# Keys and queries split into a rounded and a low part as they leave PSUM, with the sample's value row ahead of the values

## The chip, the cores and the metric

The program runs on the 8 cores of one Trainium2 chip. The cores exchange nothing: each one computes its own 256 prompt rows and one sample row. The metric is the device time of the slowest core in microseconds (us); the kernel before took 843.38 us, the median of three runs (838.48 to 843.79).

## The reference, cut to what matters

One decoder layer: an adaLN-modulated RMSNorm, one input projection, two parallel head groups, an output projection, and a SwiGLU FFN. The change touches the projection and the attention.

```python
h = _rmsnorm(x, g_pre_mix) * (1.0 + sc_m) + sh_m
z = jnp.einsum('btd,de->bte', h, w_in)
q, k, v, xr, gr = jnp.split(z, SPLITS, axis=-1)
...
def _diff_attend(q, k, v, q_pos, k_pos, lam):
    s = jnp.einsum('bqhcd,bkhcd->bhcqk', q, k, preferred_element_type=jnp.float32) * (D_HEAD_QK ** -0.5)
    dist = (q_pos[:, None] - k_pos[None, :]).astype(jnp.float32)
    bias = -_alibi_slopes()[:, None, None] * dist
    s = jnp.where(dist >= 0, s + bias[:, None], -jnp.inf)
    p = jax.nn.softmax(s, axis=-1)
    p = p[:, :, 0] - lam * p[:, :, 1]
    return jnp.einsum('bhqk,bkhd->bqhd', p.astype(v.dtype), v)
```

The prompt has 2048 rows of 1024, the attention 4 heads with 2 halves of 64 for keys and queries and 128 for values. The other head group is a width-4 convolution and an RG-LRU recurrence. A sample token per core attends to 512 cached keys and to itself.

## The kernel before, in words

There are three stages, each a block of its own with a barrier of all engines at its end: the projection, the attention and the channel mixing.

**Split products.** TensorE multiplies in a rounded format. To keep precision, each operand a is split into a rounded part (ScalarE copies a into the rounded type) and a low part (a minus the rounded part, on VectorE or GpSimd), and a product is three matmuls. For the scores the kernel stacks the two parts of the keys on the partitions: rows 0 to 63 of `k_st` hold the rounded half of a head's keys, rows 64 to 127 the low part, and the queries stand twice, so that two matmuls do (`q_hi`, then `q_lo`).

**Projection.** A core computes keys and values of all 2048 rows that it may see, in 8 groups g of 256 columns. `TILES` is the order of the output tiles: in each group 4 of the recurrence (`x`), 4 of the keys (`k`, one for each head) and 2 of the values (`v`); the last group has also 4 gates (`g`), 4 queries (`q`) and one `s` of two rows, which holds the sample's value row. TensorE goes through this list over three PSUM banks, ScalarE evacuates each tile in the same order (`evac`, L502). Keys go to HBM scratch `kz` unsplit, one store for each head and group (L530), and values to `vz`. GpSimd sums squares for the norm of the next group (`sum_squares`), VectorE does the convolution, the scan and the low parts of h and of weights. SyncE's queue loads weights and x.

**From projection to attention.** Behind its loads SyncE's queue holds: the first distance tile `dist[0]`; the keys of head 0 from `kz` into `kraw`, which is the weight buffer `raw`; the queries of head 0 (an SBUF-to-SBUF copy that shifts partitions); the small outputs; and the keys of head 1. ScalarE rounds the keys of a head with two `round_k` (L144, 128x2048 each), VectorE or GpSimd subtracts with `low_k` (L151, 64x2048). `kraw` holds one head, so keys of head h+1 are loaded when head h is split. In ScalarE's program the two `round_k` of head 1 stand between the evacuations of `v` 0 and `v` 1. The sample's row `s` is the last tile; TensorE turns it (L451) and ScalarE reads it (L658) before the barrier.

**Attention.** Eight steps s (4 heads, 2 query tiles `qt` of 128 rows). In a step TensorE makes four score pieces `score(s, u)` of 128x1024 in PSUM (u: half and key half), VectorE adds slope times distance and finds the maximum (`reduce`, L1190; it needs `dist[qt]`), ScalarE exponentiates (`exps`, L1119), VectorE combines the two halves (`combine`, L1203), TensorE turns the result (`turn`, L1028), ScalarE copies it (`copies`, L1128), and TensorE multiplies by the values one head later (`weigh`, L1040). VectorE's order is: the four reduces of step s+1, then combine(s). `low_q` (L136) stands among the reduces, `round_k` for heads 2 and 3 in ScalarE's steps by the table `ROUND_K_AT`, and `low_k` of heads 1 to 3 in GpSimd's program, between the steps of the sample's attention: gather of the cached keys (L973), product with the query (L980), a tree of six sums (L988). `dist[1]`, the second distance tile, is the first transfer that SyncE's queue issues in the attention (L928).

Of the kernel before, what the change touches and what calls it, by code (L numbers as in the profile page):

```python
# [8 lines left out]
F32 = mybir.dt.float32  # L9
F32R = mybir.dt.float32r  # L10
I32 = mybir.dt.int32
ALU = mybir.AluOpType
# [65 lines left out]


K_STORES = 16 * (NH * NG // 2 + NH // 2)  # L80
# [28 lines left out]
def load_q(e, mods, h):  # L109

    for c in range(2):
        for part in range(2):
            e.dma_start(mods["qraw"][DH * part:DH * (part + 1), c, :], mods["q"][DH * c:DH * (c + 1), h, 0:OWN]
                        ).then_inc(mods["q_in"], 16)


def load_k(e, mods, io, h, *halves):

    for c in halves:
        if h:  # L120
            e.wait_ge(mods["k_split"], 2 * (h - 1) + c + 1)
        for part in range(2):
            e.dma_start(mods["kraw"][DH * part:DH * (part + 1), c, :], io["kz"][h, DH * c:DH * (c + 1), :]
                        ).then_inc(mods["k_in"][c], 16)


def round_q(act, mods, h, to):

    act.wait_ge(mods["q_in"], 16 * 4 * (h + 1))
    act.activation(to[:], mods["qraw"], ACT.Copy, scale=SCALE / SLOPE[h]).then_inc(mods["q_rounded"], 1)  # L130


def low_q(dve, mods, h, hi, lo):

    dve.wait_ge(mods["q_rounded"], h + 1)
    dve.scalar_tensor_tensor(out=lo[:], in0=mods["qraw"], scalar=SCALE / SLOPE[h], in1=hi[:].bitcast(F32),  # L136
                             op0=ALU.mult, op1=ALU.subtract).then_inc(mods["q_split"], 1)


def round_k(act, mods, h, *halves):  # L140

    for c in halves:
        act.wait_ge(mods["k_in"][c], 16 * 2 * (h + 1))
        act.activation(mods["k_st"][h % 2][:, c, :], mods["kraw"][:, c, :], ACT.Copy).then_inc(mods["k_rounded"], 1)  # L144


def low_k(e, mods, h, *halves):
    for c in halves:
        e.wait_ge(mods["k_rounded"], 2 * h + c + 1)
        k_st, kraw = mods["k_st"][h % 2], mods["kraw"]  # L150
        e.tensor_tensor(k_st[DH:P, c, :], kraw[DH:P, c, :], k_st[DH:P, c, :].bitcast(F32), ALU.subtract  # L151
                        ).then_inc(mods["k_split"], 1)


def projection(nc, mods, io):

    with ExitStack() as ctx:  # L157
# [9 lines left out]
        w_v, w_lo = buf("w_v", [P, NW - 2 * LT, PIECE], F32R), buf("w_lo", [P, NW, PIECE], F32R)  # L167
# [7 lines left out]
        kout, vout = mods["kout"], buf("vout", [P, 2, NH * P])  # L175
# [13 lines left out]
        def w_hi(s):  # L189
            return mods["w_hi"][s // LT][:, s % LT, :] if s < 2 * LT else w_v[:, s - 2 * LT, :]  # L190
        proj = [bank(f"proj{i}") for i in range(PB)]
# [39 lines left out]
        def _(sy):  # L231
# [37 lines left out]
            sy.dma_start(mods["dist"][0], io["dist"][:, 0, :]).then_inc(d_in, 16)  # L269
            for i in range(2):  # L270
# [1567 lines left out]
```

## Time and profile before

| what | us |
|---|---|
| median of three runs | 843.38 |
| the profiled execution, span of its slowest core (core 5) | 838.5 |
| projection of core 5, to its last matmul | 443.2 |
| from there to the first score | 14.8 |
| attention, first score to the barrier | 118.0 |
| channel mixing | 262.5 |
| TensorE busy | 722.9 (86%) |
| VectorE busy | 399.5 (48%) |
| ScalarE busy | 402.0 (48%) |
| GpSimd busy | 325.6 (39%) |

The busy shares are means over the whole span. TensorE is nearly always busy in the second part of the projection and in the channel mixing, so the places where another engine or a transfer sets the pace have to be looked for by stages. The granted clock is 1.00 for most of the span and 0.50, its lower level, in stretches behind an idle TensorE.

### The profile page before, as it was taken

What the parts mean: (1) busy time and instruction counts of PE and PEld (TensorE: products, weight loads), DVE (VectorE), ACT (ScalarE), POOL (GpSimd) and SP (SyncE); (2) the same over time, 40 slices, a digit from 0 to 9 for tenths busy, and PEclk for the clock granted to TensorE, in tenths of its full rate; (3) what the DMA queues carried; (4) which work ended last, traced back from release to release, by engine and by line L of the source; (5) the groups of instructions that cost most, each with busy time, mean ns of one, the idle gap of its engine ahead of it and who ended that gap; (6) DMA issues with size and microseconds to landing.
All of it is one profiled execution on the core that took longest, in us unless ns stands there. A gap on an engine that the chain in (4) does not pass through costs nothing. (4 is left out here: it accounts for less than half of the span.)

```text
span 838.5 us, 13102 instructions; the slowest of 8 cores (823.7 to 838.5 us)
## 1 busy us (share of the span) xinstructions
PE 722.9 (86%) x5449; PEld 661.8 (79%) x5449; DVE 399.5 (48%) x530; ACT 402.0 (48%) x656; POOL 325.6 (39%) x175
## 2 busy tenths in 40 slices
PE   1678897969999999998993678799949999999994
PEld 0368797868989898988981456688949999999994
DVE  0435666381828191929470799963471222220003
ACT  0253553625655555563742655555663444444421
POOL 1235012142121304004001485323555888887842
PEclk9999998989999999999996898898988999999998
DMA  7856350505050505015668966064953556655301
GB/s 207 255 170 204 133 171 30 170 14 182 20 183 20 182 27 176 26 39 136 166 63 118 228 160 160 3 200 159 313 231 93 182 178 183 180 167 159 118 2 50
DMA packets 55725, 114.45 MB, mean 136 GB/s; under 512 B 9201, under 2 KB 32497, under 8 KB 54386
## 3 DMA queue, kind: packets, MB, share of 16 engines
q1 hardware_dynamic: 44898, 101.80, 42.3%
q10 hardware_dynamic: 10128, 9.72, 4.0%
q0 software_dynamic: 640, 2.10, 0.8%
q8 instruction: 43, 0.70, 0.4%
q14 instruction: 16, 0.13, 0.1%
HBM read 102.03 MB, written 10.52 MB: 134 GB/s over the span
## 5 line engine op out<-in xcount | busy, mean ns | idle before, releaser
L1421 PE MATMUL c_tile<-sb_h_hi,sb_w_hi 128*128 128x258 f32 x416 | 121.3, 291 | 8.0 <-DVE sb_h_lo L1655 7.5
L1421 PE MATMUL c_tile<-sb_h_lo,sb_w_hi 128*128 128x258 f32 x416 | 119.1, 286 | 0.0
L314 POOL TENSOR_TENSOR a_sq<-sb_x 128x1024 f32<-128x1024 f32 (+1 forms) x16 | 31.5, 1971 | 220.8 <-DMA sb_x<-xT 189.5
L1354 POOL TENSOR_TENSOR sb_w_o_lo<-sb_raw,sb_w_hi 128x1024 fp32r<-128x1024 f32 (+1 forms) x34 | 80.7, 2383 | 33.3 <-ACT sb_w_hi L1514 33.2
L403 PE MATMUL a_proj<-a_h_hi,sb_w_hi 128*128 128x256 f32 (+1 forms) x320 | 93.3, 292 | 0.0
L403 PE MATMUL a_proj<-a_h_hi,a_w_lo 128*128 128x256 f32 (+1 forms) x320 | 91.7, 287 | 0.0
L403 PE MATMUL a_proj<-a_h_lo,sb_w_hi 128*128 128x256 f32 (+1 forms) x320 | 91.7, 286 | 0.0
L1354 POOL TENSOR_TENSOR c_w_lo<-c_raw,sb_w_hi 128x1024 fp32r<-128x1024 f32 (+1 forms) x33 | 78.5, 2394 | 24.6 <-ACT sb_w_hi L1514 24.6
L1421 PEld LDWEIGHTS c_tile<-sb_h_hi,sb_w_hi 128*128 128x128 f32 x416 | 79.9, 192 | 9.5 <-DVE sb_h_lo L1655 7.6
L403 PE MATMUL a_proj<-sb_h_hi,sb_w_hi 128*128 128x256 f32 x256 | 77.4, 302 | 8.5 <-DVE sb_h_lo L780 3.8
L1421 PEld LDWEIGHTS c_tile<-sb_h_lo,sb_w_hi 128*128 128x128 f32 x416 | 80.4, 193 | 0.2
L403 PE MATMUL a_proj<-sb_h_hi,a_w_lo 128*128 128x256 f32 x256 | 76.1, 297 | 0.0
L403 PE MATMUL a_proj<-sb_h_lo,sb_w_hi 128*128 128x256 f32 x256 | 75.7, 296 | 0.0
L1421 PE MATMUL c_tile<-sb_h_hi,sb_w_o_lo 128*128 128x258 f32 x224 | 64.4, 287 | 0.0
L403 PEld LDWEIGHTS a_proj<-a_h_lo,sb_w_hi 128*128 128x128 f32 x320 | 62.3, 195 | 0.4
L403 PEld LDWEIGHTS a_proj<-a_h_hi,sb_w_hi 128*128 128x128 f32 x320 | 62.0, 194 | 0.7 <-ACT a_gr L518 0.2
L403 PEld LDWEIGHTS a_proj<-a_h_hi,a_w_lo 128*128 128x128 f32 x320 | 62.1, 194 | 0.0
L403 PEld LDWEIGHTS a_proj<-sb_h_hi,sb_w_hi 128*128 128x128 f32 x256 | 52.5, 205 | 9.6 <-DVE sb_h_lo L780 4.1
L151 POOL TENSOR_TENSOR sb_w_hi<-sb_raw,sb_w_hi 64x2048 fp32r<-64x2048 f32 x6 | 27.6, 4617 | 83.4 <-POOLq L157 66.4
L1675 DVE TENSOR_TENSOR c_ft<-c_sg,c_tile 128x258 f32<-128x258 f32 x22 | 9.3, 424 | 98.8 <-PE c_tile L1421 98.8
L1421 PE MATMUL c_tile<-sb_h_hi,c_w_lo 128*128 128x258 f32 x192 | 54.2, 282 | 0.0
L403 PEld LDWEIGHTS a_proj<-sb_h_lo,sb_w_hi 128*128 128x128 f32 x256 | 52.6, 206 | 0.3
(273 smaller groups left out, 1933.4 us busy)
## 6 DMA issues: line engine op xcount, KB each, us to landing
sb_raw<-w_ada SPq DMA_DIRECT2D x40, 512.0 KB, 9.5
sb_raw<-w_in SPq DMA_DIRECT2D x20, 512.0 KB, 7.7
sb_x<-xT SPq DMA_DIRECT2D x9, 1024.0 KB, 10.5
sb_raw<-kz SPq DMA_DIRECT2D x16, 512.0 KB, 9.2
sb_raw<-w_gate SPq DMA_DIRECT2D x12, 512.0 KB, 4.0
sb_raw<-w_up SPq DMA_DIRECT2D x12, 512.0 KB, 4.3
c_raw<-w_gate SPq DMA_DIRECT2D x10, 512.0 KB, 4.0
c_raw<-w_up SPq DMA_DIRECT2D x10, 512.0 KB, 4.8
```

Of the source, the lines that this page charges most:

```text
L151: e.tensor_tensor(k_st[DH:P, c, :], kraw[DH:P, c, :], k_st[DH:P, c, :].bitcast(F32), ALU.subtract).then_inc(mods["k_split"], 1)
L314: link(pool.tensor_tensor(sq[:, :, 0:W], xh, xh, ALU.mult))
L403: mm = pe.matmul(o, a, b, start=k == t == 0, stop=k == KT - 1 and t == 2)
L1354: return e.tensor_tensor(w_lo(n)[:, 0:size(n)], raw(n), w_hi(n)[:, 0:size(n)].bitcast(F32), ALU.subtract)
L1421: mm = pe.matmul(to[:, 0:W9], a[:, f], b[:, k, :], start=first and k == ks[0] and t == 0, stop=last and k == ks[-1] and t == 2)
L1675: dve.tensor_tensor(ft[:, f % 2, :], sg[:, f % 2, :], B[t % CB][:, 0:W9], ALU.mult).then_inc(gated, 1)
```

## The change

1. `evac` of a key tile writes the sum twice, `kout` (float) and `k_hi` (rounded); GpSimd subtracts the two into `k_lo` (128x256, 4 in each group, behind the sum of squares of the next group). `kz` has two planes, and a group is stored by two transfers of four heads. `evac` of a query tile writes `q_sb` and the scaled rounded query, and VectorE subtracts behind its last scan.
2. The attention loads keys and queries ready: `load_k` brings both planes straight into `k_st` (the weight buffers `w_hi`), `load_q` both parts of the queries into `q_st`. `round_k`, `low_k`, `round_q`, `low_q`, `kraw`, `qraw` and `ROUND_K_AT` are gone.
3. The tile `s` stands ahead of the two `v`; its turn comes behind `v` 0, ScalarE's read of it behind that tile's evacuation.
4. SyncE's queue: queries of heads 0 and 1 and keys of head 1 stand behind the small outputs, at the end of the projection. In the attention the values of head 0 follow `dist[1]`, then the sample's rows, the values of head 1 and the four `w_o` pieces, and then, for heads 2 and 3, queries, keys and values, each behind a wait.
5. The scratch for descriptors of software DMAs is set to 4096 bytes.

```diff
-    TILES += [(_g, "v", i) for i in range(OWN // P)]
     if _g == LASTG:
         TILES += [(_g, "s", 0)]
+    TILES += [(_g, "v", i) for i in range(OWN // P)]
...
+    for t in range(2):
+        for c in range(2):
+            for part in range(2):
+                e.dma_start(mods["q_st"][h % 2][DH * part:DH * (part + 1), t, c, :].bitcast(F32),
+                            mods["q_own"][t][DH * c:DH * (c + 1), h, :].bitcast(F32)).then_inc(mods["q_in"][h], 16)
...
+        for t in range(2):
+            e.dma_start(mods["k_st"][h % 2][DH * t:DH * (t + 1), c, :].bitcast(F32), io["kz"][t, h, DH * c:DH * (c + 1), :]
+                        ).then_inc(mods["k_in"][h], 16)
...
+            sy.wait_ge(k_hi_out, 16 * NG)
+            sy.wait_ge(k_lo_out, 16 * NG)
+            sy.wait_ge(tile_done, TILE_AT[LASTG, "g", LT - 1] + 1)
+            load_k(sy, mods, io, 0)
...
-            load_k(sy, mods, io, 1, 0, 1)
+            for h in range(2):
+                sy.wait_ge(q_split, h + 1)
+                load_q(sy, mods, h)
+            sy.wait_ge(tile_done, TILE_AT[LASTG, "q", NH - 1] + 1)
+            load_k(sy, mods, io, 1)
...
+                for i in range(NH):
+                    pool.wait_ge(evacuated, TILE_AT[g, "k", i] + 1)
+                    pool.tensor_tensor(k_lo[:, i, 0:W], kout[:, i, 0:W], k_hi[:, i, 0:W].bitcast(F32), ALU.subtract
+                                       ).then_inc(k_split, 1)
             for g in range(1, NG):
                 sum_squares(g)
+                low_k(g - 1)
...
-                    ins = act.activation(kout[:, i % 2, 0:W], src[:, 0:W], ACT.Copy)
+                    act.activation(kout[:, i, 0:W], src[:, 0:W], ACT.Copy)
+                    ins = act.activation(k_hi[:, i, 0:W], src[:, 0:W], ACT.Copy)
...
                     if last and (kind, i) == ("v", 0):
-                        round_k(act, mods, 1, 0, 1)
+                        act.wait_ge(sample_turned, 1)
+                        act.activation(mods["v_new"][:], nps[:, 0:SCOL * NH].rearrange("p (h s) -> p h s", s=SCOL)[:, :, 0],
+                                       ACT.Copy).then_inc(banks_read, 1)
...
             load_v(1)
-            load_k(sy, mods, io, 3, 0, 1)
-            sy.wait_ge(q_split, 3)
-            load_q(sy, mods, 3)
-            for h in range(2, NH):
-                load_v(h)
-
-            sy.wait_ge(k_split, 2 * NH)
             for n in range(RR):
                 sy.dma_start(mods["raw"][:, n, :], io["w_o"][n]).then_inc(mods["c_raw_in"][n], 16)
+            for h in range(2, NH):
+
+                sy.wait_ge(scored, 4 * QT * (h - 1))
+                load_q(sy, mods, h)
+                load_k(sy, mods, io, h)
+                load_v(h)
...
-            low_k(pool, mods, 1, 0, 1)
...
-            low_k(pool, mods, 2, 0)
...
-            low_k(pool, mods, 2, 1)
...
-            low_k(pool, mods, 3, 0, 1)
...
-                pe.wait_ge(q_split, h + 1)
-                pe.wait_ge(k_split, 2 * h + c + 1)
+                pe.wait_ge(q_in[h], 16 * 8)
+                pe.wait_ge(k_in[h], 16 * 4)
```

SyncE's program from `dist[0]` to the first transfers of the attention, before (`kz` are the keys' scratch, `sb_q` the queries, `a_vout` the values):

```order
L269 DMA sb_x<-dist 128x2048
L123 DMA sb_raw<-kz 64x2048 x4
L113 DMA sb_kout<-sb_q 64x256 x4
L277 DMA conv_kept<-state_conv 16x64
L279 DMA conv_new<-a_cnew 128x16
L281 DMA h_prompt<-a_hlast 128x4
L282 DMA h_sample<-a_hsamp 128x4
L123 DMA sb_raw<-kz 64x2048 x4
L285 DMA v_own<-a_vout 128x1024
L286 DMA v_new<-a_rows 1x512
```

And now, on to the values of head 0 (`sb_h_hi` and `sb_h_lo` hold the split queries):

```order
L119 DMA sb_w_hi<-kz 64x2048 x4
...
L253 DMA h_sample<-a_hsamp 128x4
L111 DMA sb_w_lo_q<-sb_h_hi 64x256 x4
L111 DMA sb_w_lo_q<-sb_h_lo 64x256 x4
L111 DMA sb_w_lo_q<-sb_h_hi 64x256 x4
L111 DMA sb_w_lo_q<-sb_h_lo 64x256 x4
L119 DMA sb_w_hi<-kz 64x2048 x4
L260 DMA v_own<-a_vout 128x1024
...
L920 DMA b_dist<-dist 128x2048
L918 DMA b_v<-vz 128x16x128
```

The 16 query transfers now stand between the small outputs and the keys of head 1, and these stand ahead of `dist[1]` in the same queue.

ScalarE's program at the end of the projection, before, from the row of the last query to the end of the block:

```order
L648 DMA q_row<-sb_q 128x4x1
L650 DMA k_row<-sb_k_new 128x4x1
L653 ACT_TABLE_LOAD
L653 ACTIVATE sb_y_mix<-sb_y_mix 128x1032
L130 ACTIVATE sb_h_hi<-sb_kout 128x512
L656 ACTIVATE sb_h_hi<-sb_y_mix 128x1032
L524 ACTIVATE a_vout<-a_proj 128x512
L535 DMA vz<-a_vout 128x512
L144 ACTIVATE sb_w_hi<-sb_raw 128x2048 x2
L524 ACTIVATE a_vout<-a_proj 128x512
L535 DMA vz<-a_vout 128x512
L526 ACTIVATE a_rows<-a_proj 2x512
```

And now:

```order
L652 ACTIVATE sb_h_hi<-sb_y_mix 128x1032
L523 ACTIVATE a_rows<-a_proj 2x512
L521 ACTIVATE a_vout<-a_proj 128x512
L537 DMA vz<-a_vout 128x512
L641 ACTIVATE sb_v_new<-a_norm 128x4
L521 ACTIVATE a_vout<-a_proj 128x512
L537 DMA vz<-a_vout 128x512
```

The two roundings of head 1's keys between the values are gone, and the sample's row is read before them.

GpSimd's program in the attention, before (`b_kp` are the cached keys and values of the sample), up to the second gather:

```order
L151 TENSOR_TENSOR sb_w_hi<-sb_raw,sb_w_hi 64x2048 x3
L973 DMA b_kp<-cache_k,sb_page_rows 128x512 x4
L980 TENSOR_TENSOR b_kp<-b_kp,b_qb 128x2560
L151 TENSOR_TENSOR sb_w_hi<-sb_raw,sb_w_hi 64x2048
L988 TENSOR_TENSOR b_kp<-b_kp 128x40x32
...
L973 DMA b_kp<-cache_v,sb_page_rows 128x512 x4
L151 TENSOR_TENSOR sb_w_hi<-sb_raw,sb_w_hi 64x2048 x2
```

And now:

```order
L953 DMA b_kp<-cache_k,sb_page_rows 128x512 x4
L957 TENSOR_TENSOR b_kp<-b_kp,b_qb 128x2560
L963 TENSOR_TENSOR b_kp<-b_kp 128x40x32
...
L953 DMA b_kp<-cache_v,sb_page_rows 128x512 x4
```

The six subtractions of keys have left it; product and tree now follow each other.

## Rows read from the trace of the kernel before

**Rows 1.** Spans and granted clocks of two of the eight cores.
```profile
core 1: 823.7 us, clock 0.963
...
core 5: 838.5 us, clock 0.950
```
**Rows 2.** Stages of core 5: length, busy PE, PEld, DVE, ACT, POOL, clock, DMA share, GB/s.
```profile
0.00:443.20 443.20, 389.72 (x3000) 353.12 (x3000) 238.40 (x315) 215.14 (x366) 93.07 (x72) 0.97 0.43 123
443.20:458.00 14.80, 0.58 (x4) 0.51 (x5) 0.13 (x1) 5.06 (x5) 0.14 (x1) 0.62 0.67 84
...
466.30:555.30 89.00, 67.61 (x301) 52.62 (x301) 77.25 (x105) 54.36 (x67) 41.47 (x20) 0.88 0.61 156
555.30:576.00 20.70, 18.89 (x140) 17.70 (x140) 8.38 (x16) 9.56 (x16) 9.72 (x5) 0.93 0.10 23
576.00:838.50 262.50, 238.30 (x1984) 232.65 (x1984) 70.33 (x90) 115.76 (x203) 172.92 (x77) 0.96 0.51 161
```
**Rows 3.** Timeline (start, duration, engine, line, tiles), core 5, projection's end.
```profile
426.11 3.53 SPq L123 DMA_DIRECT2D sb_raw<-kz  x4
...
453.15 1.91 ACT L144 ACTIVATE sb_w_hi<-sb_raw 128x2048 fp32r<-128x2048 f32 x1 [4.85 <-DMA sb_raw<-kz]
...
457.22 0.17 ACT L658 ACTIVATE sb_v_new<-a_norm 128x4 f32<-128x4 f32 x1 [0.67 <-PE a_norm L451]
...
456.60 0.58 PE L451 MATMUL a_norm<-sb_ident,a_rows 2*128 2x2 f32 x4 [13.43 <-ACT a_rows L526]
```
**Rows 4.** DMA issues (count, KB each, us to landing), core 5, from 405, from 425.
```profile
sb_raw<-kz SPq DMA_DIRECT2D x4, 512.0 KB, 7.5
...
sb_raw<-kz SPq DMA_DIRECT2D x4, 512.0 KB, 20.7
...
k_row<-sb_k_new ACTq DMA_DIRECT2D x1, 2.0 KB, 27.6
```
**Rows 5.** The second distance tile on cores 5 and 1; a stretch of key loads.
```profile
b_dist<-dist SPq DMA_DIRECT2D x1, 1024.0 KB, 8.4
...
b_dist<-dist SPq DMA_DIRECT2D x1, 1024.0 KB, 13.0
...
453.55 1.23 DVE L1190 CUSTOM_DVE_ANT_0 b_s<-b_score,b_dist 128x1024 f32<-128x1024 f32 x1 [5.17 <-DMA b_dist<-dist]
...
410.00:415.00 5.00, 5.00 (x43) 5.00 (x43) 1.29 (x2) 4.92 (x9) 0.00 (x0) 1.00 1.02 223
```
**Rows 6.** Timeline of VectorE in the attention, core 5.
```profile
482.77 1.23 DVE L1190 CUSTOM_DVE_ANT_0 sb_s_last<-b_score,sb_x 128x1024 f32<-128x1024 f32 x1 [4.91 <-PE b_score L1017]
...
491.30 5.83 DVE L136 SCALAR_TENSOR_TENSOR sb_h_lo<-sb_kout,sb_h_hi 128x512 fp32r<-128x512 f32 x1
...
501.62 6.46 DVE L1203 SCALAR_TENSOR_TENSOR sb_s_last<-sb_s_last,b_ratio 128x1024 f32<-128x1024 f32 x2
...
524.89 2.96 DVE L1199 SCALAR_TENSOR_TENSOR b_ratio<-b_sums,b_rec,sb_neglam 128x1 f32<-128x1 f32 x1
527.88 6.75 DVE L1203 SCALAR_TENSOR_TENSOR b_s<-b_s,b_ratio 128x1024 f32<-128x1024 f32 x2
...
542.11 2.48 DVE L1203 SCALAR_TENSOR_TENSOR sb_s_last<-sb_s_last,b_ratio 128x1024 f32<-128x1024 f32 x2
```
**Rows 7.** Timeline of GpSimd in the attention, core 5.
```profile
490.93 5.66 POOL L980 TENSOR_TENSOR b_kp<-b_kp,b_qb 128x2560 f32<-128x2560 f32 x1 [2.71 <-DMA b_kp<-cache_k,sb_page_rows]
...
501.65 8.51 POOL L988 TENSOR_TENSOR b_kp<-b_kp 128x1280 f32<-128x1280 f32 x6
...
523.28 9.07 POOL L151 TENSOR_TENSOR sb_w_hi<-sb_raw,sb_w_hi 64x2048 fp32r<-64x2048 f32 x2 [6.00 <-ACT sb_w_hi L144]
```
**Rows 8.** Timeline, TensorE: the product with head 0's values, core 5.
```profile
512.78 3.61 PE L1040 MATMUL b_o<-b_p_t,b_v 128*128 128x256 f32 x16
```
**Rows 9.** Timeline of the early projection: TensorE's longest wait, a key's evacuation, core 5.
```profile
176.55 1.22 PE L356 MATMUL a_norm<-a_ssum,sb_ones 128*128 128x256 f32 x2 [7.82 <-POOL a_ssum L323]
...
184.80 0.39 ACT L516 ACTIVATE sb_kout<-a_proj 128x256 f32<-128x256 f32 x1 [2.39 <-PE a_proj L403]
```

More of the change, by code:

```diff
@@ L77 @@
 RAW_W = {"x": 0, "k": LT, "g": NW, "q": NW + LT}
-K_STORES = 16 * (NH * NG // 2 + NH // 2)
 def width(g):
@@ L109, in load_q, with load_k @@
 def load_q(e, mods, h):
-    for c in range(2):
[L112 to L152, printed above, removed]
+    for t in range(2):
[3 more added lines that the diff above has]
+                            mods["q_own"][t][DH * c:DH * (c + 1), h, :].bitcast(F32)).then_inc(mods["q_in"][h], 16)
+def load_k(e, mods, io, h):
+    for c in range(2):
+        for t in range(2):
+            e.dma_start(mods["k_st"][h % 2][DH * t:DH * (t + 1), c, :].bitcast(F32), io["kz"][t, h, DH * c:DH * (c + 1), :]
+                        ).then_inc(mods["k_in"][h], 16)
 def projection(nc, mods, io):
@@ L440, in _ @@
                         tile(n)
+                    if g == LASTG and (kind, i) == ("v", 0):
+                        pe.wait_ge(evacuated, TILE_AT[g, "s", 0] + 1)
+                        pe.wait_ge(rooted, NG)
+                        for h in range(NH):
+                            mm = pe.transpose(nps[:, SCOL * h:SCOL * (h + 1)], v_row[:, h * P:(h + 1) * P],
+                                              mods["ident"][0:SCOL, 0:SCOL])
+                        mm.then_inc(sample_turned, 1)
                     if (kind, i) == norm_at(g) and g < LASTG:
@@ L841, in _ @@
             scan(LASTG)
+            for h in range(NH):
+                dve.wait_ge(evacuated, TILE_AT[LASTG, "q", h] + 1)
+                dve.scalar_tensor_tensor(out=mods["q_own"][1][:, h, :], in0=q_sb[:, h, 0:OWN], scalar=SCALE / SLOPE[h],
+                                         in1=mods["q_own"][0][:, h, :].bitcast(F32), op0=ALU.mult, op1=ALU.subtract
+                                         ).then_inc(q_split, 1)
             dve.wait_ge(col_read, ADA_LAST // QUAD)
@@ L902, in attention @@
         o_mix, ident, ones = mods["o_mix"], mods["ident"], mods["ones"]
+        TB, OB = [bank(f"turn{i}") for i in range(2)], bank("o")
         SB = [bank(f"score{i}", WIDE) for i in range(2)]
-        TB = [bank(f"turn{i}") for i in range(2)]
-        OB, AUX = bank("o"), bank("aux")
+        AUX = bank("aux")
         SA = slice(OWN, OWN + P)
-        d_in, q_in, k_split = mods["d_in"], mods["q_in"], mods["k_split"]
+        d_in, q_in, k_in = mods["d_in"], mods["q_in"], mods["k_in"]
         v_in = [sem(f"v_in{i}") for i in range(2)]
-        q_split = mods["q_split"]
         scored, reduced, expd, combined, turned, copied, weighed = (
@@ L1015, in score @@
                     k0 = WIDE * ck + CUT * t
[L1016 to L1017 removed]
+                    for i in range(2):
+                        mm = pe.matmul(SB[r % 2][:, CUT * t:CUT * (t + 1)], q_st[h % 2][:, i, c, qt * P:(qt + 1) * P],
                                        k_st[h % 2][:, c, k0:k0 + CUT], start=i == 0, stop=i == 1)
@@ L1257, in _ @@
                             sample(0)
-                        if u == 1 and s and not odd and h + 1 < NH:
-                            low_q(dve, mods, h + 1, q_hi[(h + 1) % 2], q_lo[(h + 1) % 2])
-                if s == 0:
-                    low_q(dve, mods, 1, q_hi[1], q_lo[1])
                 combine(s)
```

144 lines of the change are left out of this document (61 added, 83 removed).

## Prediction

> **What bounds the kernel now.** I read the list of cores first. Core 5 has the longest span, 838.5 us, and core 1 the shortest, 823.7, at nearly the same clock [rows 1], so I follow core 5. The profiled execution is thus 4.9 below the median of 843.4; the sum is made against 838.5, and 4.9 is added at its end.
>
> Then the windows by stage [rows 2]. To 443.2 TensorE is busy 389.7 us; the channel mixing, 262.5 long with 238.3 busy, isn't touched. Between them lie two stretches in which TensorE isn't the bound: 14.8 us up to the first score, with 0.58 us of matmuls in it, and the attention from VectorE's first use of the second distance tile (466.3) to its last combine (555.3), 89.0 us with VectorE busy 77.25 and TensorE 67.6. The first is a wait, the second is VectorE's pace. The last part (20.7 us, TensorE busy 18.9) stays.
>
> The timeline of the first stretch [rows 3]: the key load of head 1 is issued at 426.11; ScalarE's second rounding of it begins at 453.15 after waiting 4.85, and the sample's row behind it lets TensorE go at 456.60 after 13.43 idle. That load landed in 20.7 us where the one from 405 took 7.5, while `k_row`, 2 KB, took 27.6 [rows 4]. ScalarE stood in a slow transfer, and behind it in its program stood the last evacuations.
>
> Last, the timelines in the attention. VectorE waits 4.91 for a score at 482.77, has a 5.83 `low_q` at 491.30, a combine of 6.46 at 501.62, and at 524.89 and 527.88 a 2.96 and a 6.75, where the combine at 542.11 has 2.48 [rows 6]. Each of the stretched ones lies beside a GpSimd instruction: the product 490.93 to 496.59, the tree from 501.65, two `low_k` from 523.28 [rows 7].
>
> **The change, part by part.**
>
> *Projection.* Each key tile has a second write by ScalarE, 0.39 by its like [rows 9], 32 in all; it replaces a store issued per tile by two per group, so I take 0. GpSimd gets 4 subtractions a group behind the sum of squares. The longest early wait of TensorE, 7.82 at 176.55, is for that sum [rows 9], so what delays it counts: the new 0.5 MB store per group beside the load of x. Lower bound 0 (later groups are bound by TensorE, whose waits there are short: 389.7 of 443.2 busy in all). Upper bound 4.6: 0.5 MB at 223 GB/s [rows 5] is 2.3 us, in two groups. I take 1.5, nearer the lower, since only the first groups wait.
>
> *Projection to attention.* No rounding stands before the last evacuations, and `s` is no longer last. Behind the last matmul (443.2) come one evacuation of 512 columns (about 0.8, twice the 0.39 of 256), a barrier and the first score; the step from L658 (457.22+0.17) to the first score at 458.0 took 0.6 [rows 2, 3]. I allow 2.6 in all: first score at 445.8, 12.2 earlier. These 12.2 are not the gain. The next thing needed is `dist[1]`, issued at the barrier, for the fifth reduce. Before it was issued at 457.83, landed in 8.4, at 466.2, and VectorE used it at 466.3: just in time. Core 1 went early, its `dist[1]` took 13.0 and VectorE waited 5.17 for it [rows 5]. So the distance is late next. Now it also stands behind 16 query transfers (1 MB) and the keys of head 1 (2 MB), whose issues follow the split of the last query, at about 426: sixteen at some 0.6, four at 0.88 (3.53 / 4 [rows 3]), until 439.5. At the 84 GB/s of that stretch [rows 2] some 0.8 of the keys' 2 MB have moved by 445.8, and 1.2 are left. Landing: 445.8 + 10.5 (between 8.4 and 13.0) + 1.2 MB at 223 GB/s [rows 5], 5 us = 461.5. Against 466.3 that is **-4.8**. Bounds: -12 (it hides behind the four reduces of the first step, 8.3 from the first score to 466.3), and +4 (13.0 behind the whole 2 MB at 223 GB/s, 9.4, and 2 for queries that crawl: 470).
>
> The row shows the later transfer of a loaded queue landing later (13.0 against 8.4). The Trainium skill, page "DMA: Bandwidth & Descriptors", section "Two DMAs through the same engine are not ordered", states that within one queue descriptors start in order though they may overlap; by that the distance starts only when the keys have started, and the 5 us are charged in full; were they served side by side, the distance would take about 13.0 and land at 458.8.
>
> *Attention, what goes.* The 4.91 at 482.77 was TensorE waiting for head 2's rounding, which waited for its load: -4.5, as 0.4 returns by TensorE's own pace. `low_q` at 491.30: -5.8. At 524.89 and 527.88: 2.96 - 0.2 (one column) and 6.75 - 2.48, 7.0, of which I leave 0.7 to TensorE, -6.3. ScalarE's own roundings (1.91 each [rows 3]) weren't the bound. Against it 0.6 for TensorE at half clock after a wait (the product at 512.78 took 3.61, 225 ns for each 256 columns [rows 8], against some 1.8 at full). Sum **-16.0**: 89.0 becomes 73.0, with VectorE busy 77.25 - 5.8 - 6.3 = 65 of it, so VectorE remains the pace, and TensorE's 67.6, less in full clock, is no floor above it. Bounds -19 and -8 (if the stretch moves to other combines).
>
> *What GpSimd does now.* With `low_k` gone its product (5.66) and tree (8.51) fall together, on a combine each. The tree's stretch (6.46 against 2.48) is there before and after; the product's, which fell on `low_q`, now falls on a combine: **+1.5**, bounds 0 (it lies beside reduces, which read PSUM) and 5.7 (its whole length). The row shows `low_q`, some 0.6 by its size (a quarter of the combine's 2.48), ending at 497.13, right behind the product's end at 496.59 [rows 6, 7]. The Trainium skill, page "SBUF — State Buffer", section "Who interferes with whom", says that a VectorE instruction with two SBUF inputs and a GpSimd one that reads SBUF exclude each other for the whole instruction; by that the sum would have 3 to 5.7 in place of 1.5. That rule speaks against the change's gain, since the combines are such instructions.
>
> *New waits.* SyncE's queue issues queries, keys and values of head 2 behind the scores of head 0, far ahead: 2 to 3 MB at 223 GB/s by about 488, needed then: **0**, bound +3. For head 3 it first stands in `load_v(2)`, whose buffer comes free only when head 0 is weighed (512.78+3.61 = 516.4 before). From there 8 query and 4 key issues at up to 0.88 each (3.53 for four [rows 3]) are some 9 us, and 7.5 to landing [rows 4]: 16.5. TensorE needs them for the scores of step 6, by the order of the program some 11 us behind that product (a step has about 10 us of VectorE). **+5.5**, bounds 0 (issues at half that) and +8. Queued behind the waiting SyncE are only these loads and the values of head 3; whoever waits is TensorE, then VectorE. GpSimd's gathers with smaller scratch: 0, bound +6 in the sample's step (its wait for a gather was 2.71 [rows 7]); a single row hides behind VectorE's ten.
>
> *Sum.* 1.5 - 4.8 - 16.0 + 1.5 + 0 + 5.5 = -12.3, so 826.2 in an execution like the profiled one and **831** for the median.
>
> **The rivals.**
>
> *Transfers in time.* `dist[1]` lands by 454 (cores before had 8.4) and head 3's keys make it. For it: 223 GB/s at share 1.02 is quick for 2 MB. Against it: no row has a distance landing within 8.3 of its issue. 1.5 - 12 - 16.0 + 1.5 = -25: **818**.
>
> *The queue takes it back.* The distance lands at 470 (+4) and head 3's keys are 8 late, the rest as forecast: 1.5 + 4 - 16.0 + 1.5 + 8 = -1.0: **842**. For it the 20.7 and 27.6 of [rows 4], and the queue-order rule above, which would make every late key a late distance.
>
> *Slower.* One mechanism: key loads in the attention take the 20.7 of [rows 4] and not 7.5. Then head 3's keys are 5.5 + 13.2 = 18.7 late, head 2's about 13.2 - 7 = 6 (a step's slack), and the distance 4.5 later than taken: -12.3 + 13.2 + 6 + 4.5 = +11.4: **855**. It decides from a landing of about 16 us on. Against it: the 20.7 lay beside the small stores of `k_row`, whose like isn't in the attention, and the attention has 156 GB/s at a share of 0.61 [rows 2], room for more.
>
> *The change does not do what it says.* The gap stays, because what the barrier waits for is a transfer that still crawls (`k_row` landed only at about 455, 27.6 after its issue [rows 4]) and not ScalarE's program. Against it: core 1 issued its distance at 440.43 [rows 5]. Then the -16.0 and the +5.5 remain and the -4.8 falls away, 836; I count it within the third case.
>
> **How the numbers follow.** My forecast (-6 to -20) 0.46, transfers in time 0.16, the queue takes it back (-6 to +2) 0.25, slower 0.13. About 1% (8.4 us) is what a measurement of this kernel can tell from no change. Faster by over 1%: 0.40 of the first and all of the second, and a little of the third's edge, 0.58; slower 0.10 of the last; same the remaining 0.32. The range holds the first case, the upper part of the second and the third: 815 (leaving half of the second out) to 845 (leaving the last out); the likeliest alone is 823 to 837.
>
> **What would show it.** TensorE's gap at the end of the projection about 2.6, no 13.43 wait at its turn; the fifth reduce waiting for `dist[1]`, first at about 461; no wait at the third step's first reduce; a score of head 3 waiting for `k_in` some 5 us behind SyncE's last key issue; combines of 6 us only under product and tree. Wrong: a distance landing after 470 or before 455, a key load of head 2 or 3 above 16 us, TensorE waits in the early groups longer by more than 3, or a slower projection as such.

## The result, and the profile after

The changed kernel took 847.36 us, the median of 20 runs (839.87 to 875.89), against 841.72 for the kernel before in the same comparison. The ratio is 1.0054, with an interval of 1.0029 to 1.0079: slower by half a per cent. The prediction was 831 in a range of 815 to 845, with "faster" as the likeliest. A median here is of all executions, while a ratio leaves out those in which the cores of one die were held at a lower clock or that came out over 1.5% above the fastest, so a ratio need not follow from the medians beside it.

The spans and clocks, to hold against [rows 1]:

```profile
core 1: 836.2 us, clock 0.943
...
core 5: 845.6 us, clock 0.945
```

The windows of core 5 with the borders that answer to [rows 2]: last projection matmul, first score, first use of the second distance tile, start of the last combine, end of the attention.

```profile
0.00:450.30 450.30, 387.01 (x3004) 348.77 (x3004) 246.51 (x316) 220.41 (x401) 137.40 (x104) 0.97 0.47 128
450.30:455.70 5.40, 0.04 (x1) 0.00 (x0) 0.15 (x1) 0.60 (x1) 0.00 (x0) 0.72 0.86 136
455.70:470.50 14.80, 8.31 (x24) 5.28 (x24) 4.98 (x9) 4.20 (x4) 0.00 (x0) 0.73 0.95 288
470.50:561.10 90.60, 64.73 (x297) 50.45 (x298) 57.38 (x100) 43.68 (x58) 19.69 (x15) 0.85 0.64 165
561.10:581.60 20.50, 18.68 (x140) 17.46 (x140) 8.38 (x17) 9.59 (x16) 9.69 (x5) 0.94 0.00 1
581.60:845.60 264.00, 238.88 (x1984) 233.06 (x1984) 72.04 (x90) 115.92 (x202) 173.40 (x77) 0.96 0.51 160
```

The gap of 14.8 us is 5.4. In the fourth line VectorE is busy 57.4 where it was 77.25 and where I had forecast 65: the work that the change takes away is gone, and on this core GpSimd's product and tree fell into a wait and stretched nothing. But the line is 90.6 long where it was 89.0: VectorE waits now. Its four long waits:

```profile
457.93 1.23 DVE L1154 CUSTOM_DVE_ANT_0 b_s<-b_score,sb_x 128x1024 f32<-128x1024 f32 x1 [5.51 <-PE b_score L993]
...
470.48 1.23 DVE L1154 CUSTOM_DVE_ANT_0 b_s<-b_score,b_dist 128x1024 f32<-128x1024 f32 x1 [7.03 <-DMA b_dist<-dist]
...
508.44 1.23 DVE L1154 CUSTOM_DVE_ANT_0 b_s<-b_score,sb_x 128x1024 f32<-128x1024 f32 x1 [11.85 <-PE b_score L993]
...
539.88 1.22 DVE L1154 CUSTOM_DVE_ANT_0 b_s<-b_score,sb_x 128x1024 f32<-128x1024 f32 x1 [10.39 <-PE b_score L993]
```

They are the first score (its queries landed late), the second distance tile, the first score of head 2 and that of head 3. What released each stands in the timeline of SyncE's queue:

```profile
452.23 0.37 SPq L920 DMA_DIRECT2D b_dist<-dist  x1
466.46 0.38 SPq L918 DMA_DIRECT2D b_v<-vz  x1
...
472.05 9.49 SPq L932 DMA_DIRECT2D sb_raw<-w_o  x4
481.58 2.93 SPq L111 DMA_DIRECT2D sb_w_lo_q<-sb_h_hi  x4
...
487.30 2.80 SPq L119 DMA_DIRECT2D sb_w_hi<-kz  x4
518.13 0.38 SPq L918 DMA_DIRECT2D b_v<-vz  x1
...
525.29 2.45 SPq L119 DMA_DIRECT2D sb_w_hi<-kz  x4
```

Three things hold the queue. Between 452.23 and 466.46 it waits for the last store of values, which took 15.4 us to land. Then four `w_o` pieces take 9.49 us to issue (6.93 of them for the first piece alone), ahead of head 2's queries and keys, which are all issued only at 490.1. And head 3's stand behind the values of head 2, until 518.

Why everything that was issued between 434 and 450 was late shows in the DMA view of 440 to 445 (first the packets by size; then by queue: packets, MB, share of the engines; q10 is ScalarE's) and two windows:

```profile
DMA packets 924, 0.27 MB, mean 54 GB/s; under 512 B 662, under 2 KB 924, under 8 KB 924
...
q1 hardware_dynamic: 321, 0.27, 117.2%
q10 hardware_dynamic: 603, 0.00, 13.9%
```

```profile
435.00:440.00 5.00, 5.00 (x24) 2.55 (x22) 3.80 (x4) 2.27 (x2) 0.00 (x0) 1.00 1.99 11
445.00:450.00 5.00, 5.00 (x24) 3.99 (x22) 0.00 (x0) 0.17 (x1) 0.00 (x0) 1.00 1.09 15
```

603 of 924 packets belong to ScalarE's queue and carry nothing that shows in MB. By their size they are `q_row` and `k_row`, 2 KB each in elements of 4 bytes. While they last the engines are counted full and move 11 and 15 GB/s. The kernel before has such a stretch too, right behind its own two stores, which it issued at 427:

```profile
430.00:435.00 5.00, 5.00 (x24) 4.05 (x23) 3.35 (x4) 2.63 (x4) 0.00 (x0) 1.00 0.91 41
```

One profile follows one core of one run, and cores differ by ten us in when they start. So for all kernels I took the same stages from the timelines of all eight cores; the table gives the mean over the cores, in us. Groups 0 to 6 go from ScalarE's second value evacuation of group 0 to that of group 6, the last group from there to the last projection matmul, the gap to the first score, the attention to the end of the last combine, and the rest is all behind it. What lies ahead of that first evacuation, some 112 us, is not in the table.

| kernel | groups 0-6 | last group | gap | attention | gap + attention | rest |
|---|---|---|---|---|---|---|
| before | 256.4 | 69.9 | 11.7 | 101.1 | 112.9 | 280.5 |
| changed | 257.1 | 73.2 | 3.0 | 108.5 | 111.5 | 281.8 |
| x1_dist_early | 258.1 | 72.9 | 3.3 | 109.1 | 112.4 | 281.1 |
| x2_h2_first | 259.3 | 72.4 | 3.1 | 105.3 | 108.4 | 280.8 |
| x3_h3_first | 257.4 | 72.8 | 2.2 | 97.6 | 99.9 | 284.8 |
| x4_all | 257.1 | 72.7 | 4.2 | 90.9 | 95.1 | 281.4 |
| r1_rows | 257.7 | 72.7 | 2.2 | 99.6 | 101.9 | 281.2 |
| r2_all_rows | 257.5 | 73.2 | 2.2 | 83.1 | 85.3 | 281.1 |
| r3_nolow | 257.0 | 70.5 | 3.4 | 112.8 | 116.2 | 281.8 |
| r4_before_rows | 256.8 | 70.1 | 2.2 | 98.2 | 100.3 | 281.4 |
| f1_best | 259.8 | 70.6 | 2.2 | 83.0 | 85.3 | 280.8 |
| f2_before_scratch | 256.5 | 70.3 | 13.1 | 101.2 | 114.3 | 281.1 |

The change in one line: the gap gave back 8.7 us, the attention took 7.4 of it, the last group cost 3.3, and 2 are spread over the rest.

Two cautions. In the profile of x3_h3_first cores 6 and 7 have a granted clock of 0.918 and 0.926 where the others have 0.94 to 0.96, which lengthens its rest to 284.8. And r3_nolow, whose edit touches nothing in the attention, has 116.2 for gap and attention where the changed kernel has 111.5, so a difference of a few us in that column says little by itself while the transfers are late; the waits of the single cores say more.

### The profile page after: what moved, and what is told of

Same layout as the page of the kernel before. It is cut to its first block and busy times, and to the rows that moved or that the text cites. A ratio compares the mean times of both kernels' runs of the same rounds, so it can differ in the third digit from the quotient of the medians.

```text
span 845.6 us, 13119 instructions; the slowest of 8 cores (826.4 to 845.6 us)
## 1 busy us (share of the span) xinstructions
PE 717.6 (85%) x5449; PEld 655.0 (77%) x5449; DVE 389.4 (46%) x528; ACT 394.4 (47%) x680; POOL 340.2 (40%) x201
## 5 line engine op out<-in xcount | busy, mean ns | idle before, releaser
L389 PE MATMUL a_proj<-a_h_lo,sb_w_hi 128*128 128x256 f32 (+1 forms) x320 | 90.6, 283 | 0.0
L1381 PEld LDWEIGHTS c_tile<-sb_h_hi,sb_w_hi 128*128 128x128 f32 x416 | 79.6, 191 | 10.9 <-DVE sb_h_lo L1615 7.6
L389 PE MATMUL a_proj<-sb_h_hi,sb_w_hi 128*128 128x256 f32 x256 | 75.5, 295 | 12.4 <-DVE sb_h_lo L774 6.9
L310 POOL TENSOR_TENSOR sb_q<-a_kout,a_k_hi 128x256 f32<-128x256 f32 (+1 forms) x32 | 36.1, 1137 | 97.1 <-ACT a_k_hi L510 97.0
L389 PE MATMUL a_proj<-sb_h_lo,sb_w_hi 128*128 128x256 f32 x256 | 73.9, 289 | 0.0
L993 PE MATMUL b_score<-sb_w_hi,sb_w_lo_q 128*128 128x512 f32 x128 | 42.0, 475 | 34.5 <-issue 20.4
L389 PE MATMUL a_proj<-a_h_hi,a_w_lo 128*128 128x256 f32 (+1 forms) x240 | 67.7, 282 | 0.0
L993 PEld LDWEIGHTS b_score<-sb_w_hi,sb_w_lo_q 128*128 128x128 f32 x128 | 27.4, 228 | 45.6 <-issue 40.3
L389 PEld LDWEIGHTS a_proj<-sb_h_hi,sb_w_hi 128*128 128x128 f32 x256 | 50.5, 197 | 13.7 <-DVE sb_h_lo L774 7.1
L389 PE MATMUL a_proj<-sb_h_hi,a_w_lo 128*128 128x256 f32 x192 | 55.5, 289 | 0.0
```

The source lines that it names most:

```text
L310: pool.tensor_tensor(k_lo[:, i, 0:W], kout[:, i, 0:W], k_hi[:, i, 0:W].bitcast(F32), ALU.subtract).then_inc(k_split, 1)
L389: mm = pe.matmul(o, a, b, start=k == t == 0, stop=k == KT - 1 and t == 2)
L993: mm = pe.matmul(SB[r % 2][:, CUT * t:CUT * (t + 1)], q_st[h % 2][:, i, c, qt * P:(qt + 1) * P], k_st[h % 2][:, c, k0:k0 + CUT], start=i = ...
L1381: mm = pe.matmul(to[:, 0:W9], a[:, f], b[:, k, :], start=first and k == ks[0] and t == 0, stop=last and k == ks[-1] and t == 2)
```

## Experiments

**x1_dist_early.** The second distance tile goes into the free weight pieces during the last group, and the first two `w_o` pieces get a buffer of their own.

```diff
             load_k(sy, mods, io, 0)
+            for i in range(NW, NW + 2 * LT):
+                wait_split(sy, i)
+            sy.dma_start(mods["dist"][1], io["dist"][:, 1, :]).then_inc(d_in[1], 16)
```

> The changed kernel, with the second distance tile loaded into the free weight pieces at the end of the projection instead of behind the keys of head 1. Queue-order theory (each late landing is a late issue in SyncE's queue): VectorE's wait for that tile (7.03 us on core 5, 4.8 to 11.9 on the others) goes to 0, but the keys of head 2 keep their landing at about 506, so the wait in front of step 4 grows from 11.85 to some 16: net 0 to -3 us, ratio to the kernel before 1.002 to 1.005. Bytes theory (the transfers of this stretch are bound by the bandwidth, so order only shifts waits): 0. If the distance alone made the loss: -7 us, ratio 0.997.

Ratio 1.0043 (1.001 to 1.0076). No core waits for the tile any more, and the wait in front of head 2's first score is 16.6 to 20.1 us on all eight; on core 5:

```profile
501.24 1.23 DVE L1159 CUSTOM_DVE_ANT_0 b_s<-b_score,sb_x 128x1024 f32<-128x1024 f32 x1 [20.14 <-PE b_score L998]
```

Gap and attention together are 112.4 against 111.5. The late distance, on which my forecast spent most of its working, cost nothing by itself: it hid a load that was later still.

**x2_h2_first.** The `w_o` pieces go behind all heads.

```diff
-            for n in range(RR):
-                sy.dma_start(mods["raw"][:, n, :], io["w_o"][n]).then_inc(mods["c_raw_in"][n], 16)
             for h in range(2, NH):
...
                 load_v(h)
+            for n in range(RR):
+                sy.dma_start(mods["raw"][:, n, :], io["w_o"][n]).then_inc(mods["c_raw_in"][n], 16)
```

> The changed kernel, with the four w_o pieces loaded behind all heads instead of ahead of head 2's queries and keys. Queue-order theory: their issue took 9.49 us of SyncE's time, head 2's loads are issued that much sooner, the 11.85 us wait falls to about 3, the wait for head 3 (10.39) stays: -8 us against the changed kernel, ratio to before 0.996. Bytes theory: 2 MB less ahead, but the same share of 1.0 of the engines: wait falls by 3 at most, ratio 1.002.

Head 2's wait is gone on seven cores (5.84 on the eighth), in the mean from 3.9 to 0.7 us, and gap and attention are 3.1 us shorter. The ratio is 1.0164 (1.0096 to 1.0232), but it can't be laid to the edit. It rests on four runs, and in three of them the granted clock of two or four cores lay between 0.904 and 0.933, with the others at 0.939 and above. In the fourth, the profiled one, the slowest core was core 4, whose groups 0 to 6 took 267.0 us where the other seven took 254 to 261; the edit doesn't touch them. In all four the mean of the cores' spans was 833.9 to 835.2, no more than the 835.5 of the changed kernel's profile. Whether this move alone is faster or slower stays open.

What core 4 waited for in the early groups is GpSimd's sum of squares, and GpSimd for the load of x (15.57 us at the same place on core 4 of the changed kernel, and 22.06 here):

```profile
173.06 2.09 POOL L289 TENSOR_TENSOR a_sq<-sb_x 128x1024 f32<-128x1024 f32 x1 [22.06 <-DMA sb_x<-xT]
```

That holds in general: over the 96 cores of the twelve profiles the length of groups 0 to 6 follows TensorE's idle time in them, 1.06 us for each us, with a correlation of 0.89.

The 9.49 us of issue were not a price of `w_o` either: now the first four queries of head 2 take 7.63.

```profile
473.95 0.43 SPq L918 DMA_DIRECT2D b_v<-vz  x1
476.66 7.63 SPq L111 DMA_DIRECT2D sb_w_lo_q<-sb_h_hi  x4
```

Nearly all of it is one instruction, the first behind the load of values (4.84 of the 7.63, as 6.93 of the 9.49). That is so everywhere: in the twelve profiles 216 issues of queries, keys or `w_o` pieces stand right behind a load of values, and each took 1.3 to 10.9 us, 3.1 in the median; the other 3707 took 0.6 in the median. A load of values is 2048 rows of 512 bytes (128x16x128) where a load of keys has 64 rows of 8 KB; that the number of rows makes the difference is my guess, and no run tests it. Since this price stayed, what the move saved are the 2 MB ahead of the keys, and so of my two theories neither was whole.

**x3_h3_first.** Queries and keys of head 3 ahead of the values of head 2.

```diff
                 load_k(sy, mods, io, h)
-                load_v(h)
+            for h in range(2, NH):
+                load_v(h)
```

> The changed kernel, with queries and keys of head 3 issued ahead of the values of head 2, whose wait for weighed values held them until 518. Queue-order theory: issued right behind head 2's (about 490, once head 1 is scored), they land before they are needed, the wait of 10.39 us goes to 0 to 1: -10 us, ratio to before 0.993. Bytes theory: they share the stretch to 505 with head 2's keys, which land later by some 5: -4 us, ratio 1.000.

The wait for head 3 is gone on all cores, 11.6 us less in gap and attention, ratio 0.9899 (0.9828 to 0.9969), from two runs. In the queue head 3's loads now follow head 2's, and the values wait alone:

```profile
475.45 2.77 SPq L119 DMA_DIRECT2D sb_w_hi<-kz  x4
481.51 2.35 SPq L111 DMA_DIRECT2D sb_w_lo_q<-sb_h_hi  x4
...
486.40 2.48 SPq L119 DMA_DIRECT2D sb_w_hi<-kz  x4
505.60 0.38 SPq L918 DMA_DIRECT2D b_v<-vz  x1
```

**x4_all.** The three moves together.

> The changed kernel with the three moves together: distance early, w_o behind all heads, head 3 ahead of the values. Queue-order theory: the three waits of core 5 (7.0, 11.9, 10.4) all but vanish: -22 to -28 us against the changed kernel, ratio to before 0.973 to 0.980, and the removed roundings and subtractions are seen as gain: last combine about 83 us behind the first score in place of 108. Bytes theory: -8 us at most, ratio 0.996 or above.

Ratio 0.9862 (0.98 to 0.9923), between the two theories: 16.4 us less in gap and attention. Six to 15 us of wait are left in front of head 2 on every core. The queue's timeline of core 6 says why: values are loaded at 463.38, as before them their last store has to land, and head 2 stands behind. It also shows the long issue once more, right behind the values of head 1, while head 3's queries at 481.64 take 2.54 for four though the keys of head 2 (2 MB) are still on their way.

```profile
448.25 0.36 SPq L264 DMA_DIRECT2D v_new<-a_rows  x1
463.38 0.40 SPq L925 DMA_DIRECT2D b_v<-vz  x1
...
466.25 0.43 SPq L925 DMA_DIRECT2D b_v<-vz  x1
466.73 8.65 SPq L111 DMA_DIRECT2D sb_w_lo_q<-sb_h_hi  x4
...
477.98 2.62 SPq L119 DMA_DIRECT2D sb_w_hi<-kz  x4
481.64 2.54 SPq L111 DMA_DIRECT2D sb_w_lo_q<-sb_h_hi  x4
```

**r1_rows.** The changed kernel with the sample's query and key turned by TensorE (two transposes beside that of `s`) into 4 rows of 128 and stored so, 8 rows of 512 bytes in all. The two stores are also issued later, behind the first store of values and no longer ahead of it.

```diff
+                        for r, row in enumerate((q_sb[:, :, OWN:OWN + 1], mods["k_new"][:].unsqueeze(2))):
+                            mm = pe.transpose(nps[0:NH, 64 + P * r:64 + P * (r + 1)], row[:, :, 0], mods["ident"][:])
...
-                        act.dma_start(io["k_row"].rearrange("h p -> p h"), mods["k_new"][:],
-                                      allow_slow_non_contiguous=True).then_inc(row_out, 16)
+                        act.dma_start(io["k_row"], mods["qk_rows"][:, P:2 * P]).then_inc(row_out, 16)
```

> The changed kernel, with the sample's query and key turned by TensorE to 4 rows of 128 and stored as 8 descriptors of 512 B, in place of 1024 stores of 4 bytes (q_row, k_row). Theory of the small stores (they hold all 16 DMA engines from about 435 to 450, where 11 to 54 GB/s move at a share of 1.1 to 2.0): the last values land in 6 us instead of 15 to 17, SyncE goes on by about 455 instead of 466, the wait for the second distance tile falls from 4.8 to 11.9 us to 0 to 4 and that in front of step 4 from a mean of 4.4 to 0 to 1; from last projection matmul to last combine 111.5 (mean of cores) to 101; ratio to before 0.993. Rival (the 32 query copies and the keys of heads 0 and 1 fill the engines, not the rows): no change, 111.5, ratio 1.005.

Ratio 0.9929 (0.9897 to 0.996), gap and attention 101.9, as the theory of the small stores had it. The windows of core 5, to hold against 1.99 and 11 above:

```profile
435.00:440.00 5.00, 5.00 (x23) 3.50 (x22) 2.47 (x2) 2.42 (x3) 0.00 (x0) 1.00 0.42 105
440.00:445.00 5.00, 5.00 (x26) 3.88 (x25) 1.23 (x1) 2.21 (x5) 0.00 (x0) 1.00 0.89 213
```

The same query copies and keys now move at 105 and 213 GB/s (54 in the second stretch before). The queue waits for the values' store until 454.52, the distance lands in 10.0 and is waited for 0 to 2.8 us. Head 2 is waited for 0 to 6.8 us, and head 3's wait, 10 to 12 us, is as it was.

**r2_all_rows.** x4_all and r1_rows together.

> The three moves together (distance early, head 3 ahead of the values, w_o last) and the rows of the sample as 8 descriptors. Theory of the small stores: the wait of 6 to 15 us in front of step 4, which is left with the three moves, goes; from last projection matmul to last combine 95.1 to 84 (8 steps of VectorE at about 10); ratio to before 0.973. Rival: the queue copies and 2 MB of keys for each head are the load, 95.1 stays, ratio 0.986.

Ratio 0.9713 (0.965 to 0.9776). On seven cores VectorE has no wait for a score above 2.5 us, on core 5 one of 7.11 for head 2; the attention is 83.1 us where it was 101.1.

**r3_nolow.** GpSimd's 32 subtractions cut to one column each, so the keys' low parts are left out.

```diff
-                    pool.tensor_tensor(k_lo[:, i, 0:W], kout[:, i, 0:W], k_hi[:, i, 0:W].bitcast(F32), ALU.subtract
+                    pool.tensor_tensor(k_lo[:, i, 0:1], kout[:, i, 0:1], k_hi[:, i, 0:1].bitcast(F32), ALU.subtract
```

> The changed kernel with GpSimd's 32 subtractions for the keys' low parts cut to one column each: the low parts are left out, everything else, the stores among it, is as it was. Theory (GpSimd beside VectorE's convolution and scan stretches the way to the gates, TensorE's longest wait in the last group 5.18 against 3.32 before): last group from 73.2 us (mean of cores) to 70, groups 0 to 6 unchanged at 257, ratio to before 1.001. Rival (ScalarE's second write of each key, or the second plane's stores, cost it): last group stays at 73.

With four runs (842.71 to 877.22) there is no ratio for it; the stages decide. The last group is 70.5 against 73.2 (69.9 before), groups 0 to 6 are as they were, and so the stores and ScalarE's second write, which are still there, cost no more than some 0.6 there. In the changed kernel's last group VectorE's twelve convolution products stand beside three of the subtractions, and the gates behind them:

```profile
395.82 2.43 POOL L310 TENSOR_TENSOR sb_q<-a_kout,a_k_hi 128x258 f32<-128x258 f32 x3
```

```profile
396.80 6.47 DVE L718 SCALAR_TENSOR_TENSOR a_u<-a_xr,a_lv,a_u 128x256 f32<-128x256 f32 x12
```

```profile
404.09 1.23 PE L354 MATMUL a_gate<-a_u,a_wg 128*128 128x258 f32 x2 [5.18 <-DVE a_u L725]
```

The products took 5.09 before, and 5.09 again without the subtractions; TensorE waited 3.32 for the gates before, and 3.36 without them. All eight cores agree within 0.1 us in each of the three kernels. This wait accounts for 1.8 of the 2.7 us; where the other 0.9 lie stays open.

```profile
389.18 5.09 DVE L719 SCALAR_TENSOR_TENSOR a_u<-a_xr,a_lv,a_u 128x256 f32<-128x256 f32 x12
```

**r4_before_rows.** The kernel before, with its rows turned and stored in the same way, nothing else. Here too the stores now follow the first store of values; no run moves them without turning them, so the size of the pieces and the place are not told apart.

> The kernel before, with only the sample's query and key turned and stored as 8 descriptors. Theory of the small stores: the keys of head 1 (20.7 us to landing on core 5) land in 8 to 10, ScalarE no longer waits for them, from last projection matmul to first score 11.7 (mean of cores) to 3 to 5, last matmul to last combine 112.9 to 106; ratio to before 0.993 to 0.997, and the change's aim is had without it. Rival: gap stays above 9.

Ratio 0.9862 (0.9823 to 0.9901), better than expected. The gap is 2.2 where it was 11.7, with both roundings of head 1 still between the values: the key loads land in 7.4, and ScalarE doesn't wait for them. The issues of 415 to 450 and ScalarE's timeline:

```profile
sb_raw<-kz SPq DMA_DIRECT2D x8, 512.0 KB, 7.4
```

```profile
429.51 3.72 ACT L144 ACTIVATE sb_w_hi<-sb_raw 128x2048 fp32r<-128x2048 f32 x2 [0.83 <-ACT a_sq L654]
```

**f1_best.** r2_all_rows, and GpSimd's subtractions of the last group wait for the convolution; the store of their plane goes one tile later.

```diff
+                if g == LASTG:
+                    pool.wait_ge(conved, NG)
```

> The three moves and the sample's rows as 8 descriptors, and GpSimd's four subtractions of the last group wait until VectorE's convolution is done (the store of that plane goes one tile later). Theory (they stretched the convolution by about 1.4 us and the gates behind it): last group from 73.2 us (mean of cores) to 70 to 71, the rest as with the four moves (85.3 from last projection matmul to last combine); ratio to before 0.966 to 0.970. Rival (the loss in the last group lies elsewhere): last group 73, ratio 0.971.

Ratio 0.9692 (0.965 to 0.9734), median 817.96 against 844.69: faster than the kernel before and, by its ratio, than the changed one (1.0054). The last group is 70.6, and the products take 5.09 on every core. Groups 0 to 6 came out at 259.8 in this profile, above every other, so I can't say from the ratio alone that the last edit pays; the stage says it.

**f2_before_scratch.** The kernel before with the smaller scratch for descriptors of software transfers.

```diff
-    nc = _bacc.Bacc("TRN2", target_bir_lowering=False, num_devices=1)
+    nc = _bacc.Bacc("TRN2", target_bir_lowering=False, num_devices=1, dynamic_dma_scratch_size=4096)
```

> The kernel before with only the scratch for descriptors of software transfers at 4096 bytes. Theory: no change (the two gathers of 4 each are the only such transfers): ratio 0.997 to 1.003, gathers' issue rows at 0.95 to 1.13 us as before. Rival: the smaller ring delays the gathers, VectorE waits for the sample's product, up to +6 us.

Ratio 0.9992 (0.9961 to 1.0023). The fifth edit costs nothing that shows.

## Why the prediction was wrong, step by step

What failed are the new waits in the attention: head 2 was put at nothing, and head 3 at half its size. From VectorE's first use of the second distance tile to the last combine the forecast was -9.0 us (-16.0 + 1.5 + 0 + 5.5). In the mean over the cores that stretch went from 90.9 to 93.1, +2.2. Of the 11.2 between them the waits for head 2 (3.9 where I had 0) and head 3 (11.0 where I had 5.5) make 9.4. Ahead of that stretch the projection cost 2.5 more than I had, and the way from there to the distance tile gave 1.2 less.

**Projection, +1.5 (0 to 4.6).** Mis-sized and misplaced. By the table the means are +0.7 in groups 0 to 6 and +3.3 in the last group, 4.0. I charged the new store beside x in the first groups, and had put GpSimd's share at nothing. What cost were GpSimd's subtractions, by the rows above those beside VectorE's convolution, in the one group whose gates TensorE waits for (r3_nolow, 2.7 of the 3.3). [rows 9] show a wait for GpSimd's sum, and I looked for no other way in which its work could be late or make late; what I wrote of GpSimd beside VectorE I applied to the attention only.

**First score 2.6 behind the last matmul.** It came at 3.0 in the mean, and 5.4 on core 5, where the queries landed late. The step held, but I had read its worth from core 5 alone: the gap was 14.8 there and 11.7 in the mean, so 8.7 us were to be had and not 12.2. Nor was the change's order needed for it: r4_before_rows has 2.2 without it. I had seen that ScalarE "stood in a slow transfer" and `k_row` at 27.6 us [rows 4], and took the slow transfer as given.

**Second distance tile, a wait of 7.4 (461.5 less 454.1).** It was 7.03 on core 5 and 8.1 in the mean. Before, four of the eight cores had waited for it too, 3.0 to 6.2 us, 2.3 in the mean; core 5 was one of those that had not. Its first use came 22.0 us behind the last projection matmul before and 18.4 now, a gain of 3.6 in the mean where I had 4.8. The size was nearly right by luck, as cause and worth were wrong. The keys ahead of it were not what made it late, since with the rows stored otherwise it landed in 10.0 behind the same keys on core 5, and its first use came 10.6 behind the last matmul in the mean, about where "transfers in time" had it. And taking it off (x1_dist_early) gained nothing, since head 2 came later. The sum of single waits isn't the gain of taking them away one by one.

The Trainium skill, page "DMA: Bandwidth & Descriptors", section "Rules for kernel authors", says that a last dimension that isn't contiguous lowers to one descriptor per element. The 603 packets of ScalarE's queue that carry 0.00 MB agree with it.

**Head 2, 0 (bound +3).** This step failed in its mechanism. The wait was 11.85 on core 5 and 3.9 in the mean, and 16.6 to 20.1 where the distance was early. I had the loads issued "far ahead" and didn't follow SyncE's program up to them: a wait for the last store of values (15.4 us to land), the sample's rows, 2 MB of values, and the `w_o` pieces, which the change had moved ahead of the heads and which stand in its diff.

**Head 3, +5.5 (0 to 8).** The mechanism was right, the term was mis-sized: 10.39 on core 5, 9.9 to 13.0 over the cores, beyond the bound, and x3_h3_first takes it away whole. In the mean this is the largest single miss. Counted from the end of head 0's product (518.1), the keys landed 19.7 behind it where I had 16.5, and TensorE stood waiting from 10.0 behind it where I had 11.

**What goes in the attention, -16.0.** Right in size once the transfers are out of the way. r4_before_rows and r2_all_rows store the rows alike; from the first use of the second distance tile to the last combine they take 90.5 and 75.9, 14.6 less, where -16.0 and the +1.5 below give 14.5. In the changed kernel all of it went into the new waits.

**GpSimd's product on a combine, +1.5 (0 to 5.7).** In the changed kernel it fell into VectorE's wait for head 2 on core 5 and stretched nothing there; on the other seven cores one VectorE instruction beside it took 4.8 to 6.6 us, ahead of waits that were to come anyway. Where no wait covered it, in f1_best on core 1, it cost 4.25 of the bound's 5.7: a one-column instruction of 0.22 us took 4.47. On six other cores of f1_best a small instruction beside the product took 3.2 to 5.6. GpSimd's product and tree, and VectorE:

```profile
481.05 5.60 POOL L968 TENSOR_TENSOR b_kp<-b_kp,b_qb 128x2560 f32<-128x2560 f32 x1 [7.04 <-DMA b_kp<-cache_k,sb_page_rows]
486.73 8.55 POOL L974 TENSOR_TENSOR b_kp<-b_kp 128x1280 f32<-128x1280 f32 x6
```

```profile
482.20 4.47 DVE L1174 SCALAR_TENSOR_TENSOR b_ratio<-b_sums,b_rec,sb_neglam 128x1 f32<-128x1 f32 x1
486.70 6.51 DVE L1178 SCALAR_TENSOR_TENSOR sb_s_last<-sb_s_last,b_ratio 128x1024 f32<-128x1024 f32 x2
```

The small instruction ends at 486.67, the product at 486.65. The Trainium skill, page "SBUF — State Buffer", section "Who interferes with whom", says that the loser blocks for the whole instruction; these rows agree with it. My 1.5 was too small for it.

**The rivals.** "The queue takes it back" came true in kind, but its place was named as the distance and head 3, and its price of 842 left out head 2 and the last group. "Slower" named key loads of over 16 us in the attention; on core 5 the four of head 2 took 11.0 to 16.8 and those of head 3 5.3 to 10.6, so head 3 was late by its issue and not by its landing, though the sign was right. Together: -8.7 (gap), +7.4 (attention), +4.0 (projection) and 1.3 in the rest make +4.0 in the mean; the spans' mean went from 831.3 to 835.5.

Three things stay open: why the load of x, on which the length of groups 0 to 6 hangs, lands later on some cores of some runs; the 1.0164 of x2_h2_first; and why the issue behind a load of values is the long one.

## What to carry to other kernels

Before a move is priced, ask why the transfer that it works around is slow. Here 4 KB of element-wise stores made the gap that the change went round; turning them into rows alone gains 1.4% (r4_before_rows, 0.9862). On top of that the change as it stood loses (r1_rows, 0.9929), and with its loads in order it gains (r2_all_rows, 0.9713). With its loads in order it also pays without the rows, 1.4% (x4_all, 0.9862); the two together with the moved subtractions give 3.1% (f1_best).

When the preparation of an operand is moved out of a stage, the loads of the ready operand become the stage's clock. Write down, for each of them, every wait and every MB ahead of it in its queue, and issue it when its buffer is free, not behind something that waits for another buffer.

Work for a second engine is free only where the first one isn't late; here four small subtractions of GpSimd's cost some 3 us in the one group where VectorE was on the path.

Take the size of a wait from all cores. Core 5 alone showed a gap of 14.8 us and no wait for the distance; the mean was 11.7, and four cores waited.

## What the runs showed of the hardware

While some 1024 stores of 4 bytes were under way, the 16 DMA engines were at a counted share of 1.1 to 2.0 for 15 us, with 11 to 54 GB/s for everyone (435 to 450, core 5 of the changed kernel). With 8 rows of 512 bytes in their place the first 10 us of that stretch ran at 0.42 and 0.89, with 105 and 213 GB/s (r1_rows). The last 256 KB store of values took 15.4 us to land in the one and 5.3 in the other.

An issue isn't always cheap. Four transfers of 64 KB took 2.9 us to issue on SyncE, and 7.6 to 8.7 right behind a load of values; four `w_o` pieces took 9.49 there. The first of the four takes most of it. MB that are still on their way don't do it by themselves: behind 2 MB of keys four queries took 2.54 (x4_all).

A GpSimd instruction with its inputs in SBUF can hold even the smallest VectorE one: 0.22 us became 4.47 beside the product of 5.60, and twelve convolution products 6.47 in place of 5.09 beside three subtractions.
